# Index products of two heads at a time, with the keys' low part on 64 rows

## The edit

index_order deals out units of two heads for each chunk in the prompt tiles; the sample tile keeps one head at a time. A unit runs the two high passes first, each into its own bank, and then the two low passes. In the prompt tiles a low pass takes only the 64 rows with the query's high part, so that the product of the two low parts is left out: rows 0 to 63 for the first head, rows 64 to 127 for the second. As the order is now counted in units, "scale" and "x" come after 8 and 14 index products where there are two chunks (7 and 13 before), and after 4 and 8 where there is one (4 and 7 before).

```diff
+def heads_together(t):
+    return 1 if t == SAMPLE else 2
...
 def index_order(t):
-    order, steps = [], [("index", h, c) for h in range(heads_of(t)) for c in range(len(chunks_of(t)))]
+    together = heads_together(t)
+    order, units = [], [[("index", h + i, c) for i in range(together)]
+                        for h in range(0, heads_of(t), together) for c in range(len(chunks_of(t)))]
     before = done = AHEAD.get(t, 0)
-    spread = -(-len(steps) * 3 // 4)
-    for i, step in enumerate(steps):
-        order.append(step)
+    spread = -(-len(units) * 3 // 4)
+    for i, unit in enumerate(units):
+        order += unit
...
-                    if kind != "index":
+                    if kind != "index" or h % heads_together(t):
                         continue
                     a, b = chunks_of(t)[c]
-                    key = ("index", h, c, t)
-                    wait_free(pe, key)
-                    out = of(key)[:, 0:b - a]
-                    pe.matmul(out, iqT[:, h, :], kiT_hi[:, a:b], start=True, stop=False)
-                    pe.matmul(out, iqT[:, h, :], kiT_lo[:, a:b], start=False, stop=True).then_inc(*fills(key))
+                    both = [("index", h + i, c, t) for i in range(heads_together(t))]
+                    for i, key in enumerate(both):
+                        wait_free(pe, key)
+                        pe.matmul(of(key)[:, 0:b - a], iqT[:, h + i, :], kiT_hi[:, a:b], start=True, stop=False)
+                    for i, key in enumerate(both):
+                        r = slice(0, P) if t == SAMPLE else half_rows(i)
+                        pe.matmul(of(key)[:, 0:b - a], iqT[r, h + i, :], kiT_lo[r, a:b], start=False, stop=True)\
+                          .then_inc(*fills(key))
```

## The computation

```python
def dsa_attend(q, qi, wi, qpos, k, v, ki, kpos, topk):
    # qi (B,Q,8,64), ki (B,L,64), wi (B,Q,8)
    logits = jax.nn.relu(jnp.einsum('bqhd,bld->bqhl', qi, ki))
    index = jnp.einsum('bqhl,bqh->bql', logits, wi).astype(jnp.float32)
    admissible = (kpos // CHUNK)[None, :] <= (qpos // CHUNK)[:, None]
    index = jnp.where(admissible[None], index, -jnp.inf)
    top_val, sel = lax.top_k(index, topk)
    ...
```

## The kernel as it stood

| what | before |
|---|---|
| median of three runs | 829.03 us |
| span of the profiled execution | 829.7 us, its own time among 827.64 to 831.55 us |
| TensorE matmuls | 766.2 us busy, 92% |
| TensorE weight loads | 641.8 us, 77% |
| VectorE | 484.5 us, 58% |
| ScalarE | 337.0 us, 41% |
| chain that ended last | TensorE 56%, VectorE 22%, DMA 6%, ScalarE 6%, issue 6% |
| index passes L1011 (high), L1012 (low) | 108 each |

### Profiler output for the unedited kernel

One profiled execution on the slowest core, in us unless ns is written; L12 is line 12 of the kernel. 1 busy time (PEld: TensorE's weight loads), 2 busy tenths in 40 slices (PEclk: granted clock), 3 DMA queues, 4 the chain that ended last, 5 costly groups with the idle time before them and its releaser, 6 DMA issues.

```text
span 829.7 us, 12299 instructions
## 1 busy us (share of the span) xinstructions
PE 766.2 (92%) x4167; PEld 641.8 (77%) x4167; DVE 484.5 (58%) x1188; ACT 337.0 (41%) x759; POOL 168.0 (20%) x361
## 2 busy tenths in 40 slices
PE   6899989899999898997999999999999999999993
PEld 5688868787878788877788887888788688888882
DVE  6543687979797897889756332323465533332244
ACT  6555565757575665667462111111245210101110
POOL 1332314131302113020203211222240111100111
PEclk9998999999999999999999999999999999999997
DMA  9620030303022010031446112222576632333431
GB/s 295 210 85 23 25 116 16 115 10 103 19 77 79 9 65 29 26 83 46 136 163 156 64 66 70 70 70 70 162 230 194 181 95 90 106 101 126 126 102 38
DMA packets 36863, 79.80 MB, mean 96 GB/s; under 512 B 13712, under 2 KB 14880, under 8 KB 35536
## 3 DMA queue, kind: packets, MB, share of 16 engines
q1 hardware_dynamic: 29968, 59.81, 23.1%
q0 software_dynamic: 6416, 19.31, 7.4%
q10 hardware_dynamic: 432, 0.09, 0.1%
HBM read 58.67 MB, written 20.53 MB: 95 GB/s over the span
## 4 chain that ended last, share of the span: by engine, by line
PE 56%; DVE 22%; DMA 6%; ACT 6%; issue 6%; POOL 2%; DVEq 0%; SPq 0%; ACTq 0%; POOLq 0%
PE bank L909 40%; DVE probs L1781 3%; PE bank L928 3%; DVE work L1632 3%; DMA xT<-turned_x 3%; DVE w_lo L1526 2%; PE bank L1086 2%; PE bank L941 2%; PE bank L1075 2%; DMA turned_x<-xT 1%; DMA stage<-in_w_out 1%; PE bank L1011 1%; DVE idx L1613 1%; DVE work L1667 1%; DVE top L1665 1%
## 5 line engine op out<-in xcount | busy, mean ns | idle before, releaser
L909 PE MATMUL bank<-w_hi,xT 128*128 128x512 f32 (+1 forms) x1040 | 335.9, 392 | 6.8 <-DVE xT L1559 4.0
L909 PEld LDWEIGHTS bank<-w_hi,xT 128*128 128x128 f32 x1040 | 194.6, 190 | 50.7 <-DMA xT<-turned_x 4.8
L909 PE MATMUL bank<-w_lo,xT 128*128 128x512 f32 (+1 forms) x520 | 200.5, 386 | 0.0
L909 PEld LDWEIGHTS bank<-w_lo,xT 128*128 128x128 f32 x520 | 99.0, 190 | 17.2
L1086 PE MATMUL bank<-v_sb,pT 128*128 128x64 f32 x648 | 87.9, 272 | 6.5 <-ACT pT L1334 6.3
L1086 PEld LDWEIGHTS bank<-v_sb,pT 128*128 128x128 f32 x648 | 81.8, 193 | 11.3 <-ACT pT L1334 10.6
L909 PE MATMUL bank<-w_hi,mT 128*128 128x512 f32 x256 | 82.9, 397 | 1.6 <-DVE w_lo L1526 1.6
L1334 ACT COPY pT<-bank 128x384 f32<-128x384 f32 (+3 forms) x108 | 50.7, 476 | 74.2 <-PE bank L1075 72.7
L1075 PE MATMUL bank<-ident,probs 128*128 128x128 f32 (+1 forms) x284 | 47.6, 280 | 17.9 <-ACT probs L1323 17.6
L909 PEld LDWEIGHTS bank<-w_hi,mT 128*128 128x128 f32 x256 | 48.1, 188 | 14.4 <-DVE w_lo L1526 3.2
L1323 ACT ACTIVATE probs<-probs,low 128x128 f32<-128x128 f32 (+7 forms) x60 | 47.9, 799 | 27.0 <-DVE low L1781 27.0
(11 more groups left out here) (231 smaller groups left out, 1246.1 us busy)
## 6 DMA issues: line engine op xcount, KB each, us to landing
xT<-turned_x SPq DMA_DIRECT2D x34, 512.0 KB, 4.0
stage<-in_w_in SPq DMA_DIRECT2D x40, 256.0 KB, 2.8
turned_x<-xT SPq DMA_DIRECT2D x9, 1024.0 KB, 5.2
xin<-in_x_prompt SPq DMA_DIRECT2D x16, 256.0 KB, 3.9
y_row<-in_x_prompt SPq DMA_DIRECT2D x16, 256.0 KB, 5.3
stage<-in_w_out SPq DMA_DIRECT2D x16, 256.0 KB, 3.0
out<-y_row POOLq DMA_DIRECT2D x16, 256.0 KB, 2.4
early<-in_w_in SPq DMA_DIRECT2D x3, 1024.0 KB, 6.8
```

What stands on the lines that cost most here:

```text
L909: mm = pe.matmul(out, (lo if which == 2 else hi)[:, k, :], (w_lo if which == 1 else w_hi)[slot][:, k, 0:width], start=(i == 0), stop=(i == ...
```

## Timing with the edit

Run time went up by 1.5%.

| | before | changed |
|---|---|---|
| median | 828.53 us (4 runs, 827.64 to 831.55) | 842.35 us (4 runs, 838.92 to 844.42) |
| ratio | | 1.0151, 95% interval 1.0115 to 1.0186 |
| span of the profiled execution | 829.7 us | 842.9 us |

What follows compares the result with a forecast made beforehand. It took TensorE's queue and VectorE's threshold search, in turn, to end the prompt tiles' index stage. From 829.0 us it took 1.4 for TensorE and 3.3 for x, added 2.0 for dependent sums: 826.3 us, range 820 to 833.

Steps and rivals of the forecast that it cites:

- the order as 1.3 us gained: Index stage of the prompt tiles: 3.3 us saved by the later x, less 2.0 us for directly dependent sums.
- the later turn of x: Prompt tiles: x one index product later leaves one index sum fewer behind it; six searched tiles save 3.3 us.
- sums that depend on the one just ahead: VectorE, two-chunk tiles: every second sum directly follows the one it adds to; 2 us more, an estimate without a row.
- two low passes on different row halves run side by side: TensorE, prompt tiles: 96 low passes become 48 pairs; if side by side, one pass goes per pair.
- The price of a trip into the 64-row form and back: TensorE, every pair: 0.12 us per trip, read from the sample tile; 48 trips cost 5.8 us.
- the net on TensorE: Prompt tiles: 8.6 us saved less 5.8 us of trips, 2.8 us less; half, 1.4 us, counted on the path.
- the saved passes: TensorE, prompt tiles: 48 passes of about 0.18 us at mean width 384, 8.6 us saved.
- The strongest way to slower: Row halves run one after the other, nothing saved, 5.8 us of switching on the path: 833.5 us; slower overall 0.22.

## Afterwards

### Why the prediction was wrong

It forecast 826.3 us and a small gain; the kernel took 842.35 us, 13.8 more than before and outside its range of 820 to 833.

The main cause of the measured outcome is the order in which the products are dealt out. With that order alone, every pass on 128 rows, the kernel took 838.99 us, 10.1 us more than the 828.87 us before. About half of this is the new sequence of products in tiles of two chunks (alone, 834.36 us against 829.39 before), and about half the positions of the projection's pieces, of scale and of x, now counted in units of two products (alone, 833.55 us). The forecast had booked the order as 1.3 us gained: 3.3 us off for the later turn of x, 2.0 us on for sums that depend on the one just ahead. The 64-row passes then bring no gain: with pairs on 128 rows the kernel took 839.45 us, with 64 rows 842.35, and the intervals of the two (1.0113 to 1.0146 and 1.0115 to 1.0186) overlap, so that the last 2.9 us are not separated from nothing.

Step by step:

- That two low passes on different row halves run side by side was right. They start together, and at 512 columns the next matmul comes 0.43 us behind them, and 0.42 us behind a single 64-row pass. The Trainium skill, "TensorEngine Tiling (Array Packing)", section "Tiling Modes", says the same: different tiles can load and multiply in parallel.
- The price of a trip into the 64-row form and back was too low by three times. The prediction took 0.12 us from one place in the sample tile, with matmuls of 64 columns. Here it is 0.39 us: 0.10 us ahead of the pair, 0.19 behind it, 0.11 more before the second matmul after it. With 64-row passes in the old order, one head at a time, 96 trips made the prompt's part of the profile 21.9 us longer (858.46 us in all, a single run). The same section of the Trainium skill says that a change of tiling mode, unlike one of tile, drains TensorE; the gaps on both sides of the 64-row passes agree with it.
- So the net on TensorE was not 2.8 us less but about 10 us more: 48 trips at 0.39 us, 19 us, against 8.6 us for the saved passes.
- That turning x one product later drops a sum from the path and gains 3.3 us failed. The positions alone cost 4.2 us. Fewer sums do follow x, but VectorE makes x's low part after more sums than before, and TensorE needs that part to go on: its waits for it grew from 4.0 to 6.3 us, which is 2.3 of the 4.2 us at most. This gain was counted on VectorE's queue without asking who else waits there. Moving x forward by one unit in the changed kernel brought those waits from 6.2 to 3.4 us and no gain (844.74 us), so that which of the positions matters stays open.
- The sums that follow directly on the one they add to were seen, and priced at 2 us without a row. A run with the sequence alone shows 0.71 us from sum to sum where one depends on the last and 0.53 where not, at 384 columns; 8 such sums in each of four tiles make 6 us, and 5.0 us were measured. That the two come so near is partly luck: the four tiles grew by 0.8, 3.0, 0.1 and 0.2 us in the profile, and not by 1.5 each. With all heads of a chunk in a row, 14 such sums a tile, it was 10.3 us. The Trainium skill, "VectorE: DVE Perf Modes", section "The DRAIN you can't avoid", says of chained copies that a semaphore after each costs nothing extra. No run here leaves the semaphores out. But here each sum also waits for the sum it adds to, and a wait on the instruction directly ahead costs 0.18 us against a wait on the one before it.
- The strongest way to slower, 833.5 us, assumed that the row halves don't overlap. They do; the slowdown came from the steps that the prediction had booked as gain or as small change.

One thing is not separated from the order: the granted clock. With the order alone it was 0.979 on average over the run, 0.988 before; had TensorE been the limit all along, this would be 7.4 of the 10.1 us (an estimate, 0.0089 of 838 us). The lower clock comes with the order, but what brings it is open. With all heads of a chunk in a row it stayed at 0.988 and the kernel was 10.3 us slower all the same, so that dependent sums cost their time without it.

The costs don't add up: TensorE's 10 us and the order's 10 us make 13.8 us together, since both lie in the same index stages. When ScalarE and VectorE took the products of the changed kernel in an order with six of eight dependent sums removed, the time stayed at 843.20 us, and VectorE stood idle for products that TensorE had not finished (1.07 and 1.24 us in tile 5, 0.28, 0.79 and 0.30 in tile 4).

### What to carry to other kernels

A change that groups work for one engine also changes the order for those behind it. Price that order from rows: which instruction now follows directly on the one whose result it takes, and who waits for work that has moved back. Here a trip cost 0.39 us and a saved pass of 512 columns gave back 0.23, so that one saved pass for a trip can't earn its price at any of these widths. By these numbers passes on half the rows could pay where several saved passes share one trip; no run here tried that.

### What the runs showed of the hardware

- A trip from 128-row to 64-row matmuls and back took 0.39 us at 512 columns, whether one or two 64-row passes lay in it. Two on different row halves started 3 ns apart (median of their recorded starts).
- A VectorE sum that waits for the sum directly ahead of it started 0.18 us later than one that waits for the sum before that (0.71 and 0.53 us from start to start at 384 columns, 0.85 and 0.67 at 512).
- From 207.9 to 211.3 us in the changed kernel the granted clock was 0.50, 1.2 GHz in place of 2.4, and passes of 512 columns came 0.43 us apart instead of 0.23. An idle time of TensorE of 1.56 us had ended 1.2 us earlier. The length of an idle time alone doesn't foretell it: the clock stayed full behind 1.49 us with the order alone (at 203.26) and 1.78 us with the positions alone (at 128.63), and was half behind 0.94 us in the kernel before (at 33.90).
